# Two LayerNorm scheduling edits in a two-layer hybrid decoder: split statistics matmuls, convolution LayerNorm placed inside the attention loop

## The edit

Two edits. The statistics matmuls of the two LayerNorms of `h` are emitted in two parts: those of chunks 0 to 6 right behind chunk 6 (`m == KD - 2`) of the projection ahead, the one of chunk 7 in `layer_norm`. The convolution's LayerNorm becomes a function that is called inside the attention loop, behind the third item.

```diff
-        def mm(out, pairs, tag="A"):
+        def mm(out, pairs, tag="A", first=True, last=True):
...
-            fns = [fac(out, l, r, i == 0, i == n - 1) for i, (l, r) in enumerate(pairs)]
+            fns = [fac(out, l, r, first and i == 0, last and i == n - 1) for i, (l, r) in enumerate(pairs)]
...
+        def ln_stats_part1(nch, ones_ref, tiles_):
+            res = {}
+            assert 3 * len(tiles_) <= 7
+            for (t0, n) in tiles_:
+                pm, pq = bank(), bank()
+                pmr, pqr = ps.r(pm, pm + n), ps.r(pq, pq + n)
+                mm(pmr, [(ones_ref, yb.r(c * TM + t0, c * TM + t0 + n)) for c in range(nch - 1)], "L", True, False)
+                mm(pqr, [(ones_ref, ysq.r(c * TM + t0, c * TM + t0 + n)) for c in range(nch - 1)], "L", True, False)
+                res[t0] = (pm, pq)
+            return res
+
+        def layer_norm(ybuf, ystride, nch, ones_ref, t0, n, gcol, bcol, outs, part1=None):
+            if part1 is None:
...
+            else:
+                pm, pq = part1[t0]
+                pmr, pqr = ps.r(pm, pm + n), ps.r(pq, pq + n)
+                c = nch - 1
+                mm(pmr, [(ones_ref, yb.r(c * TM + t0, c * TM + t0 + n))], "L", False, True)
+                mm(pqr, [(ones_ref, ysq.r(c * TM + t0, c * TM + t0 + n))], "L", False, True)
...
-                    for (t0, n) in tiles:
-                        layer_norm(ycv, TM, KC, onesC.r(0, 128), t0, n,
...
+                    def conv_ln():
+                        for (t0, n) in tiles:
+                            layer_norm(ycv, TM, KC, onesC.r(0, 128), t0, n,
...
                     prev = None
+                    cl_at = min(2, len(att_items) - 1)
                     for idx, (t0, nq, kts, hk) in enumerate(att_items):
                         pts = att_p1(idx, t0, nq, kts, hk)
                         if prev is not None:
                             att_p2(*prev)
                         prev = (idx, t0, nq, hk, pts)
+                        if idx == cl_at:
+                            conv_ln()
                     att_p2(*prev)
...
                                 ln_pre(h, TM, m, t0, n)
+                            if m == KD - 2:
+                                hst[0] = ln_stats_part1(KD, onesD.r(0, 128), tiles)
                     for (t0, n) in tiles:
-                        h_ln(lambda c: pcol(l, C.c_l1g + c), lambda c: pcol(l, C.c_l1b + c), t0, n)
+                        h_ln(lambda c: pcol(l, C.c_l1g + c), lambda c: pcol(l, C.c_l1b + c), t0, n, hst[0])
```

More of the change, by code:

```diff
@@ L409, in ln_pre @@
             P.op("act", lambda e: e.activation(ysc.ap, yc.ap, AF.Square), [yc], [ysc])
[L411 to L416, removed]
+        def ln_stats_part1(nch, ones_ref, tiles_):
[10 more added lines that the diff above has]
+            if part1 is None:
+                pm = bank()
+                pq = bank()
+                pmr, pqr = ps.r(pm, pm + n), ps.r(pq, pq + n)
+                mm(pmr, [(ones_ref, yb.r(c * TM + t0, c * TM + t0 + n)) for c in range(nch)], "L")
+                mm(pqr, [(ones_ref, ysq.r(c * TM + t0, c * TM + t0 + n)) for c in range(nch)], "L")
+            else:
+                pm, pq = part1[t0]
+                pmr, pqr = ps.r(pm, pm + n), ps.r(pq, pq + n)
+                c = nch - 1
+                mm(pmr, [(ones_ref, yb.r(c * TM + t0, c * TM + t0 + n))], "L", False, True)
+                mm(pqr, [(ones_ref, ysq.r(c * TM + t0, c * TM + t0 + n))], "L", False, True)
             ms, m2r, rs = mean_sb.r(0, n), m2.r(0, n), rstd.r(0, n)
@@ L445, in layer_norm, with h_ln @@
                         oc.ap, yc.ap, func, bias=bc_.ap, scale=gc_.ap), [yc, gc_, bc_], [oc])
-        def h_ln(gcol, bcol, t0, n):
-            layer_norm(h, TM, KD, onesD.r(0, 128), t0, n, gcol, bcol, [(hb, TM, AF.Identity), (h, TM, AF.Identity)])
+        def h_ln(gcol, bcol, t0, n, part1=None):
+            layer_norm(h, TM, KD, onesD.r(0, 128), t0, n, gcol, bcol, [(hb, TM, AF.Identity), (h, TM, AF.Identity)], part1)
         for sq in range(C.NSEQ):
@@ L483, in build @@
                     NVl = l * C.NV
+                    hst = [None]
                     hbr = lambda k, t0, n: hb.r(k * TM + t0, k * TM + t0 + n)
@@ L581, in build @@
                             P.op("pool", lambda e, s_=s_, d_=d_: e.tensor_copy(d_.ap, s_.ap), [s_], [d_])
-                    for (t0, n) in tiles:
-                        layer_norm(ycv, TM, KC, onesC.r(0, 128), t0, n,
-                                   lambda c: pcol(l, C.c_clg + c), lambda c: pcol(l, C.c_clb + c),
-                                   [(_CSBuf(ar, o_cs), TM, AF.Silu)])
+                    def conv_ln():
+                        for (t0, n) in tiles:
+                            layer_norm(ycv, TM, KC, onesC.r(0, 128), t0, n,
+                                       lambda c: pcol(l, C.c_clg + c), lambda c: pcol(l, C.c_clb + c),
+                                       [(_CSBuf(ar, o_cs), TM, AF.Silu)])
                     att_items = []
@@ L798, in build @@
                                 ln_pre(h, TM, m, t0, n)
+                            if m == KD - 2:
+                                hst[0] = ln_stats_part1(KD, onesD.r(0, 128), tiles)
                     for (t0, n) in tiles:
-                        h_ln(lambda c: pcol(l, C.c_l2g + c), lambda c: pcol(l, C.c_l2b + c), t0, n)
+                        h_ln(lambda c: pcol(l, C.c_l2g + c), lambda c: pcol(l, C.c_l2b + c), t0, n, hst[0])
                     zr = ar.r(o_vt, o_vt + (C.NB + 1) * 384)
```

## What the kernel has to compute

```python
z = h @ w_in + b_in                      # q | k | v | c_val, c_gate | gates
a = swa_sink_attention(q, k, v, sinks, rel_bias)     # window 128, 16 meta keys, 8 heads
c = c_val * sigmoid(c_gate)
c = causal_dwconv(c, conv_dw, conv_dw_b)             # 31 taps, 512 channels
c = silu(layer_norm(c, conv_ln_g, conv_ln_b))
mixed = sigmoid(g_attn) * (a @ w_attn_proj) + sigmoid(g_conv) * (c @ w_conv_proj)
h = layer_norm(alpha * h + mixed @ w_out, ln1_g, ln1_b)
u, g = split(causal_dwconv(h @ ffn_w_up, ffn_dw, ffn_dw_b))      # 3 taps, 2 x 2816
h = layer_norm(alpha * h + (gelu(g) * u) @ ffn_w_down, ln2_g, ln2_b)
```

## Where the time went without the edit

| what | value |
|---|---|
| time, median of 2 runs | 7031.31 us (6922.9 and 7139.72) |
| the profiled execution, its own time | 6952.6 us |
| its span (slowest core, core 2) | 6950.8 us |
| TensorE matmul busy | 5310.8 us, 76% of the span |
| VectorE, ScalarE, GpSimd busy | 2994.2, 2417.7, 1592.6 us |
| mean granted TensorE clock of the 8 cores | 0.853 to 0.863 |
| chain that ended last, by engine | PE 71%, DVE 8%, ACT 6%, issue 6%, DMA 4%, POOL 4% |

### One profiled run, no edit

How to read it: one execution, slowest core, us unless ns; L and a number is a source line. 1 busy time by engine, 2 the same in 40 slices (tenths; PEclk the granted TensorE clock), 3 DMA queues, 4 the chain that set the end, 5 groups by cost and what they waited for, 6 DMA issues and landing times.

```text
span 6950.8 us, 100638 instructions; the slowest of 8 cores (6863.5 to 6950.8 us)
## 1 busy us (share of the span) xinstructions
PE 5310.8 (76%) x30000; PEld 2923.9 (42%) x30000; DVE 2994.2 (43%) x7016; ACT 2417.7 (35%) x4402; POOL 1592.6 (23%) x2676
## 2 busy tenths in 40 slices
PE   3787868878678786688867888678885788858878
PEld 2575643333333333334345767333332333323333
DVE  3444443444334444343444435444344343444444
ACT  2333443233323333332344334433233333243233
POOL 1121221222212222221222212222122221222221
PEclk9897978989779897898977989789797798979989
DMA  5352644537535364363643636436363464535644
GB/s 99 50 84 44 95 84 62 83 47 106 88 61 75 50 107 76 61 87 54 96 72 61 88 49 101 72 61 93 55 90 71 62 95 68 81 63 82 90 61 70
DMA packets 570464, 520.48 MB, mean 75 GB/s; under 512 B 92608, under 2 KB 560192, under 8 KB 569952
## 3 DMA queue, kind: packets, MB, share of 16 engines
q0 software_dynamic: 558080, 473.99, 46.5%
q1 hardware_dynamic: 11872, 40.05, 1.7%
HBM read 971.18 MB, written 16.78 MB: 142 GB/s over the span
## 4 chain that ended last, share of the span: by engine, by line
PE 71%; DVE 8%; ACT 6%; issue 6%; DMA 4%; POOL 4%; DVEq 0%; ACTq 0%; POOLq 0%; SPq 0%
PE t_ps L358 18%; PE t_ps L360 9%; PE t_ps L356 9%; PE t_ps L352 7%; PE t_ps L359 7%; PE t_ps L353 7%; PE t_ps L355 4%; PE t_ps L357 4%; DVE t_h L432 3%; DVE t_rstd L429 2%; PE t_ps L623 2%; PE t_ps L354 2%; DMA t_wb<-w_in 2%; POOL t_h L433 2%; PE t_ps L624 2%
## 5 line engine op out<-in xcount | busy, mean ns | idle before, releaser
L358 PE MATMUL t_ps<-t_hb,t_wb 128*128 128x512 bf16 (+2 forms) x7040 | 1316.4, 344 | 340.5 <-ACT t_hb L437 253.9
L358 PEld LDWEIGHTS t_ps<-t_hb,t_wb 128*128 128x128 bf16 x7040 | 698.0, 99 | 906.9 <-issue 375.8
L352 PE MATMUL t_ps<-t_hb,t_wb 128*128 128x512 bf16 (+2 forms) x2560 | 488.2, 355 | 332.6 <-ACT t_hb L437 150.9
L433 POOL TENSOR_TENSOR t_h<-t_h,t_rstd 128x512 f32<-128x512 f32 (+2 forms) x400 | 520.3, 1333 | 787.8 <-DVE t_h L432 787.8
L360 PE MATMUL t_ps<-t_ar,t_wb 128*128 128x512 bf16 (+2 forms) x3520 | 633.7, 343 | 29.5 <-DVE t_ar L771 29.5
L356 PE MATMUL t_ps<-t_hb,t_wb 128*128 128x512 bf16 (+2 forms) x2560 | 508.9, 354 | 87.1 <-DMA t_wb<-w_in 87.1
L769 ACT ACTIVATE t_glb<-t_ps,t_pvec 128x512 f32<-128x512 f32 (+2 forms) x440 | 265.5, 604 | 773.3 <-PE t_ps L359 706.7
L408 ACT ACTIVATE t_yb<-t_h 128x128 bf16<-128x128 f32 (+3 forms) x592 | 253.4, 428 | 805.9 <-DVE t_h L797 518.5
L771 DVE SCALAR_TENSOR_TENSOR t_ar<-t_ps,t_pvec,t_glb 128x512 bf16<-128x512 f32 (+2 forms) x440 | 284.4, 647 | 523.4 <-ACT t_glb L769 514.3
L352 PEld LDWEIGHTS t_ps<-t_hb,t_wb 128*128 128x128 bf16 x2560 | 259.6, 102 | 555.3 <-issue 373.1
L353 PE MATMUL t_ps<-t_ar,t_dg 128*128 128x512 bf16 (+2 forms) x2480 | 454.3, 346 | 38.9 <-POOL t_ar L556 22.0
(11 more groups left out here) (110 smaller groups left out, 7153.7 us busy)
## 6 DMA issues: line engine op xcount, KB each, us to landing
t_wb<-w_up POOLq DMA_DIRECT2D x160, 1024.0 KB, 15.4
t_wb<-w_in POOLq DMA_DIRECT2D x112, 1024.0 KB, 10.4
t_wb<-w_dn POOLq DMA_DIRECT2D x64, 1024.0 KB, 10.5
t_wb<-w_out POOLq DMA_DIRECT2D x32, 1024.0 KB, 17.2
t_wb<-w_dn POOLq DMA_DIRECT2D x32, 768.0 KB, 11.0
t_wb<-w_ap POOLq DMA_DIRECT2D x32, 512.0 KB, 13.8
t_wb<-w_cp POOLq DMA_DIRECT2D x32, 512.0 KB, 12.0
t_iob<-x SPq DMA_DIRECT2D x32, 512.0 KB, 4.0
```

Source lines behind the costliest of these rows:

```text
L352: def _f_A(o, l, r, a, b): return lambda e: e.matmul(o.ap, l.ap, r.ap, start=a, stop=b)
L358: def _f_U(o, l, r, a, b): return lambda e: e.matmul(o.ap, l.ap, r.ap, start=a, stop=b)
L433: P.op("pool", lambda e, yc=yc: e.tensor_tensor(yc.ap, yc.ap, rs.ap, ALU.mult), [yc, rs], [yc])
```

## A guess before measuring

TensorE, running its queue in order and waiting around every LayerNorm, was taken to set the pace; 96 us lost by the split and about 32 us won in attention gave +64 us on about 6938: 7002 us, range 6925 to 7095.

## Measured

The edit cost 1.6% of the run time.

| what | before | after |
|---|---|---|
| ratio after to before | | 1.0161, 95% interval 1.0131 to 1.0191 |
| undisturbed times | 6922.9, 6941.87, 6945.83 us | 7044.63, 7049.81, 7050.79 us |
| median of all runs | 7191.19 us (10) | 7340.05 us (11) |
| profiled execution, slowest core | 6950.8 us | 7111.6 us |
| cores 0 to 3, spans | 6868.8 to 6950.8 us | 7001.6 to 7050.3 us |

The kernel became 1.6% slower, about 111 us on 6938. The medians of all runs hold executions in which one die ran at a lower granted clock for a cause outside the kernel, as cores 4 to 7 did in the profiled execution of the kernel after; the ratio and the times called undisturbed leave those out.

What follows compares the result with a forecast made beforehand.

Steps and rivals of the forecast that it cites:

- the split statistics: Two LayerNorms of `h` per layer pass, 32 in all: 3.0 us lost each, 96 us in all.
- the win in attention: Convolution's LayerNorm inside the attention loop, 16 times: 2.0 us won each, about 32 us.
- new wait: Ahead of chunk 7: TensorE waits for chunk 6's eviction and casts, about 1.7 us per LayerNorm.
- statistics matmuls moved ahead of chunk 7: 14 of the 16 statistics matmuls run before chunk 7, 3.2 us per LayerNorm.
- shorter tail: First statistics matmul to variance operation: 3.79 us becomes about 1.9 us, bounded by mean copy and square.
- the step that failed: Convolution to value product behind the idle stretch: 31.6 us against 21.8 plus three items, 11.8; 2.0 us won each.
- The extra table load: Attention loop: one extra exp table load, 1.28 us, counted inside the convolution LayerNorm's estimate.
- The rival of the forecast: Gap ahead of chunk 7 halves speed there and in statistics, some 4 us more each, 7130 us; slower 0.12.

## Looking back

### Why the prediction was wrong in size

Forecast was +64 us (7002 us), with 96 us lost by the split statistics and 32 us won by the convolution's LayerNorm inside the attention loop. Measured is a ratio of 1.0161, +111 us, with undisturbed times of 7045 to 7051 us. The direction and the loss by the split were right; the win in attention was not there. Between the traces it is +124 us: the split cost 92 us, 4 less than forecast, attention 23 us instead of winning 32, and mixing 8.

**Main cause: the split, +92 us of 124 between the traces.** With the split alone the mean core lost 117 us, 99 of them in the stretches of the two LayerNorms of `h`. A first part that sums chunks 0 to 6 right behind chunk 6 needs the chunk just multiplied. TensorE runs in order, so chunk 7 cannot start while the eviction and cast of chunk 6 are under way.

**Split, term by term.** The forecast was 1.7 us of new wait, plus 3.2 us of statistics matmuls moved ahead of chunk 7, minus 1.9 us of shorter tail: 3.0 us for each of 32 LayerNorms. In one-tile passes the distance from the last matmul of chunk 6 to the first of chunk 7 grew from 0.22 to 5.2 us, 1.8 of them the wait; behind the output projection the end of chunk 7 to the next use of TensorE shrank from 27.2 to 25.1 us. That is 2.9 us net. All 32 together cost 92 us against 96 forecast: 3.1 us each in one-tile passes and 2.2 in two-tile passes, which have hardly any new wait. Idle time in the two projections rose by 45 us, the new wait behind chunk 6; 32 us more idle time stand in the tails, since the mean copy and its square (0.70 us each) were hidden by statistics matmuls before and are not now. Letting the first part sum only chunks 0 to 5, still behind chunk 6, took the new wait away and 72 of the 99 us with it, some 14 of them by a higher clock in that run and not by the wait; this confirms that term as the larger one. The 27 us that stay are moved matmuls that the tail does not give back in full.

**Attention: the step that failed.** The forecast put the time from the convolution to the value product behind the long idle stretch at 31.6 us with the edit and 21.8 before, and took three attention items (scores and value product of each) off what follows, 3.93 us each, 11.8 in all: 2.0 us won per pass, 32 us in all. It so priced the same matmuls at the same, full clock in both orders, and named a drop of the clock only as a risk of the split. The idle time came as forecast: with the LayerNorm in the loop as the only edit, the statistics of `h` unsplit, TensorE was idle 34 us less in attention (mean of 8 cores), 1.7 us in each one-tile pass. But the matmuls of the same stretch were busy 46 us longer, so that attention lost 12 us.

In one-tile passes the 2.0 us forecast as won became 2.3 us lost, and the 4.3 us between them are these. Behind the idle stretch, 8 value and 6 score groups took 37.2 us before, at a mean clock of 0.80; with the edit 5 value and 3 score groups took 27.5 us at 0.57, and in over half of the passes (55 of 96) at 0.50 throughout. Three items fewer saved 9.7 us, not 11.8. In the pass of the kernel before whose rows stand ahead of the forecast it could be seen: from the first to the third value product behind its idle stretch it was 12.5 us, where two items at the full clock take 7.9. Ahead of that product the edit cost 12.0 us, not 9.8: it starts at 34.0 us instead of 22.0. In 45 of 96 passes the clock there stayed at 1.00 and it started at 32.7; in the others the clock was at half for a part of that stretch too, and it started at up to 36.5. So 3.4 of the 4.3 us go with the clock, and 0.9 us are a longer chain. In the 4 two-tile passes the edit did win, 3.8 us each. As a whole the kernel with this edit alone took 6963.4 us against 6919 before.

**The test of that.** With 52 extra matmuls, whose result nobody reads, put into the gap in one-tile passes of that kernel, the same groups behind it took 21.0 us instead of 27.5, and the kernel 6853.75 us against 6963.4. With the same matmuls in the gap of the kernel before, the clock fell behind them instead, the groups took 44.5 us instead of 37.2, and the kernel 7025.79 us. Both ways the time behind the gap went with the granted clock, at the same instructions and the same starting point. The kernel before as it was shows it too: these same instructions took from 33.3 us in passes with a clock of 0.91 to 48.3 us in passes with 0.50. The Trainium skill, "TensorE: Matmul & The Clock Gate", section "Part 1: The HAM clock gate (the "warmup" mystery)", says that the throttled state is the default and that activity releases it. The trace agrees only in part: the gap is followed by half clock, but 28.9 us of attention matmuls, with TensorE busy 25.45 of the last 29 us, did not release it in 10 of 12 one-tile passes of core 0.

**The extra table load** was foreseen and is small: one more load per pass, 1.28 us each, 20 us of ScalarE in all. It does not stand inside the gap but ahead of it, in front of the first exponentials, and TensorE waits 0.83 us for these in each one-tile pass. "ScalarE activation tables: per-element evaluation and per-set limits" of the Trainium skill, section "What a function is on this engine", gives 1283 ns for the switch between functions of different sets; the trace agrees.

**The rival of the forecast**, that the short wait ahead of chunk 7 would halve the clock for chunk 7, did not come: in the one-tile passes of core 3, chunk 7 behind the output projection took 1.51 us from its first to its last matmul before and after, at a clock of 1.00.

**What stays open.** Why the clock stays at half so long: the same code in the kernel before left half clock after 17 us in some passes and after 65 in others, and the filling that held the clock in one order did not in the other. Why mixing grew by 8 to 13 us, where both the clock and a wait for a weight transfer vary from core to core. And why the two edits, each alone, sum to 135 us by the mean core and together to 124. The convolution's LayerNorm was only tried behind the third item; other places were not tried.

### What to carry to other kernels

A matmul group that is pulled forward to shorten a later tail must not read the product just made: on an in-order queue leave at least one block of independent work between a producer and the group that needs it. Look, too, at what ran beside the moved matmuls, since it becomes the new tail. And price work that follows a long TensorE gap at the clock that rows show behind that gap, not at the full one: moving work from behind the gap to ahead of it only pays if what remains does not stay at half clock for longer. Here 34 us less idle time came with 46 us more matmul time.

### What the runs showed of the hardware that was not expected

- After a gap of about 13.7 us the granted clock was 0.50 for the remaining 28.9 us of the attention loop in 10 of 12 one-tile passes of core 0 of the kernel after, though TensorE was busy 25.45 of the last 29 us. The same groups ran at 0.96 in the pass shown, and at 0.87 in the mean of all, when the gap had been filled.
- The clock can fall without a long gap. With 52 matmuls of 512 columns in it, only about 2.4 us of idle time were left in the kernel before, and the clock was still at 0.51 for the 48 us behind it in the pass shown (0.59 in the mean of all), where 0.76 was granted in a pass without the filling (0.80 in the mean).
- Adding 624 matmuls that nobody reads made the kernel with the convolution's LayerNorm in the loop, its only edit, 110 us faster (6963.4 to 6853.75 us); adding the same to the kernel before made it 107 us slower (6919 to 7025.79 us).
